# Hybrid encoder trunk on eight cores: order of the opening loads, place of the diagonal-block build, and a pairwise wait in the first projection

### What is the reference?

```python
h = rms_norm(x, norm_g)
proj = h @ w_in                       # 1024 x 2816
q, k, v, g_attn, u_conv, g_conv = jnp.split(proj, SPLITS, axis=-1)
attn = windowed_gqa(q, k, v, sink)    # 8 heads x 64, 2 kv heads, |t-s| <= 128
conv = conformer_conv(u_conv, ...)    # GLU, depthwise conv of 31 taps, layer norm, swish
mix = concatenate([attn * silu(g_attn), conv * silu(g_conv)])
y = rms_norm(x + mix @ w_out, final_g)
```

### What was edited?

Three edits. The four operations that build DG move on GpSimd from in front of the weight issues to behind the last of them (`w13`). Unit 1's x is no longer loaded right behind unit 0's: the small constants go ahead of it, and it waits until slice `w2` has landed. And `k` of unit 0 no longer waits for all eight normalized chunks of x, but for each pair of them as it comes to it.

```diff
--- before.py
+++ after.py
@@ -72,9 +72,9 @@
 POOL_FIRST = (
     "w0 w1 w2 w3 w4 w5 w6 w7 w8 w9 w10 w11 w12 w13",
     "",
-    "")
+    "dg0 dg1 dg2 dg3")
 SP_FIRST = (
-    "ldt ldt+1 c",
+    "ldt c ldt+1",
     "",
     "ldt R")
 
@@ -315,7 +315,7 @@
         full = [sem("full%d" % b) for b in range(8)]
         free = [sem("free%d" % b) for b in range(8)]
 
-        s_xt, s_xr, s_xsq, s_ssq, s_newton, s_xsh = sem("xt"), sem("xr"), sem("xsq"), sem("ssq"), sem("newton"), sem("xshift")
+        s_xn0, s_xt, s_xr, s_xsq, s_ssq, s_newton, s_xsh = sem("xn0"), sem("xt"), sem("xr"), sem("xsq"), sem("ssq"), sem("newton"), sem("xshift")
         s_hsh, s_R, s_gat, s_gct = sem("hshift"), sem("R"), sem("ga_tanh"), sem("gc_tanh")
         s_pt, s_den, s_ma = sem("pt"), sem("den"), sem("ma")
         s_y32, s_yb, s_stat = sem("y32"), sem("yb"), sem("stat")
@@ -374,6 +374,8 @@
                             h.dma_start(out=XT[:, 2 * p:2 * p + 2, :].rearrange("p k c -> p (k c)"),
                                         in_=xT_d[0, :, 1024 * p:1024 * p + 1024]).then_inc(s_x0[p], 16)
                     else:
+                        if x == 1:
+                            h.wait_ge(s_w[2], 16)
                         if x >= 2:
 
                             released(h, ("rb", 0 if x == 2 else x - 1, ()))
@@ -424,6 +426,10 @@
             def chunk(stage, c0, x0):
                 P = room(stage)
                 for kc in range(KC):
+                    if stage == ("k", 0, ()) and kc in (0, 2, 4):
+                        t.wait_ge(s_xn0, kc // 2 + 1)
+                    elif stage == ("k", 0, ()) and kc == 6:
+                        released(t, ("rb", 0, ()))
                     m = t.matmul(P, lhsT=weight(kc, c0, 128), rhs=xn_of(stage[1], kc, x0, 512),
                                  start=(kc == 0), stop=(kc == KC - 1))
                 m.then_inc(full[use[stage][0]], 1)
@@ -449,7 +455,7 @@
             t.wait_ge(s_memset, 3)
             for kind, x, ix, _ in pe_walk:
                 stage = (kind, x, ix)
-                if first_proj.get(x) == stage:
+                if x and first_proj.get(x) == stage:
 
                     released(t, ("rb", x, ()))
                 for n in first_use.get(stage, ()):
@@ -799,6 +805,8 @@
                                                    op0=ALU.mult, op1=ALU.mult)
                     if ix[0] == 3:
                         o.then_inc(release(rb), 1)
+                    elif x == 0:
+                        o.then_inc(s_xn0, 1)
                 elif kind in ("gad", "gcd"):
                     src = (kind[0:2], x, ix)
                     to = SGA[:, ix[0], :] if kind == "gad" else SGC[:, ix[0], :]
@@ -962,13 +970,6 @@
             g.memset(onesb[:], 1.0).then_inc(s_memset, 1)
             g.memset(VP[:, :, :, 64:65], 1.0).then_inc(s_memset, 1)
             g.iota(Di, pattern=[[1, 128]], base=0, channel_multiplier=-1).then_inc(s_iota, 1)
-            g.wait_ge(s_const["id32"], 16)
-            g.wait_ge(s_const["dww"], 16)
-            for q in range(4):
-                g.tensor_tensor(out=DG[:, 4 * q:4 * q + 4, :, :].rearrange("p c m o -> p (c m) o"),
-                                in0=id32.unsqueeze(1).to_broadcast([128, 32, 32]),
-                                in1=dww[:, 32 * q:32 * q + 32].unsqueeze(2).to_broadcast([128, 32, 32]),
-                                op=ALU.mult).then_inc(s_dg, 1)
 
             for kind, x, ix, _ in pool_walk:
                 if kind == "w":
@@ -988,6 +989,14 @@
                     else:
                         g.dma_start(out=Wo[:, 2 * (x - 10):2 * (x - 10) + 2, :].rearrange("p k c -> p (k c)"),
                                     in_=wout_d[x - 10, :, :]).then_inc(s_w[x], 16)
+                elif kind == "dg":
+                    if x == 0:
+                        g.wait_ge(s_const["id32"], 16)
+                        g.wait_ge(s_const["dww"], 16)
+                    g.tensor_tensor(out=DG[:, 4 * x:4 * x + 4, :, :].rearrange("p c m o -> p (c m) o"),
+                                    in0=id32.unsqueeze(1).to_broadcast([128, 32, 32]),
+                                    in1=dww[:, 32 * x:32 * x + 32].unsqueeze(2).to_broadcast([128, 32, 32]),
+                                    op=ALU.mult).then_inc(s_dg, 1)
                 elif kind == "yp":
                     c = ix[0]
                     g.wait_ge(s_y32, 4 * x + c + 1)
```

### What does the profiler show before the change?

One profiled execution on the slowest core, in us unless ns is written; L12 is line 12 of the kernel. 1 busy time (PEld: TensorE's weight loads), 2 busy tenths in 40 slices (PEclk: granted clock), 3 DMA queues, 4 the chain that ended last, 5 costly groups with the idle time before them and its releaser, 6 DMA issues.

```text
span 1225.4 us, 28718 instructions; the slowest of 8 cores (1214.6 to 1225.4 us)
## 1 busy us (share of the span) xinstructions
PE 1147.1 (94%) x9548; PEld 554.5 (45%) x9548; DVE 853.8 (70%) x1610; ACT 699.8 (57%) x1029; POOL 288.3 (24%) x410
## 2 busy tenths in 40 slices
PE   1798999999999999999999999999999999999875
PEld 0444444444444444454444444444444444444432
DVE  4445676858677695868678695867769576777686
ACT  3245475746566575656647565564666556564662
POOL 4001131312213131222213122221312222131233
PEclk9999899999999999999999999999999999999997
DMA  6992415235342523435252333525233352514404
GB/s 177 195 186 73 108 71 145 84 138 125 121 125 105 146 92 130 125 128 141 101 158 105 109 103 138 142 96 151 104 115 97 138 142 104 143 36 141 139 2 171
DMA packets 61487, 148.60 MB, mean 121 GB/s; under 512 B 7456, under 2 KB 40480, under 8 KB 59168
## 3 DMA queue, kind: packets, MB, share of 16 engines
q1 hardware_dynamic: 58752, 138.75, 36.6%
q0 software_dynamic: 2016, 7.87, 4.1%
q10 hardware_dynamic: 576, 0.15, 0.1%
HBM read 85.66 MB, written 33.55 MB: 97 GB/s over the span
## 4 chain that ended last, share of the span: by engine, by line
PE 82%; DVE 5%; issue 5%; DMA 3%; POOL 3%; ACT 1%; DVEq 0%; ACTq 0%; POOLq 0%
PE ps L438 18%; PE ps L572 18%; PE ps L427 17%; PE ps L539 10%; PE ps L489 5%; PE ps L508 5%; PE ps L519 3%; PE ps L480 2%; DMA sb_Wp<-w_in 2%; DVE sb_T L929 2%; POOL sb_MA L1017 1%; PE ps L528 1%; DMA sb_MTC<-dww 1%; DVE sb_T L941 1%; PE ps L551 1%
## 5 line engine op out<-in xcount | busy, mean ns | idle before, releaser
L427 PE MATMUL ps<-sb_XN,sb_Wp 128*128 128x512 bf16 x1152 | 269.2, 381 | 0.0
L676 ACT ACTIVATE sb_PT<-ps 128x1024 bf16<-128x1024 f32 x188 | 191.0, 1020 | 100.7 <-PE ps L508 99.4
L438 PE MATMUL ps<-sb_XN,sb_Wp 128*128 128x512 bf16 (+1 forms) x1024 | 237.1, 375 | 0.4 <-ACT sb_TH L660 0.4
L841 DVE TENSOR_TENSOR sb_PT<-sb_PT,sb_ET 128x1024 bf16<-128x1024 bf16 x192 | 143.3, 764 | 73.2 <-ACT sb_PT L676 73.2
L1017 POOL TENSOR_TENSOR sb_MA<-sb_TO,sb_SGA 128x256 bf16<-128x256 f32 x128 | 97.9, 765 | 363.3 <-DVE sb_TO L855 357.0
L427 PEld LDWEIGHTS ps<-sb_XN,sb_Wp 128*128 128x128 bf16 x1152 | 107.4, 98 | 129.7 <-issue 13.9
L438 PEld LDWEIGHTS ps<-sb_XN,sb_Wp 128*128 128x128 bf16 x1024 | 92.6, 98 | 104.5 <-issue 12.7
L949 DVE TENSOR_TENSOR sb_XTOK<-ps,sb_XTOK 128x1024 f32<-128x1024 f32 x60 | 73.4, 1223 | 92.6 <-PE ps L572 92.4
L572 PE MATMUL ps<-sb_Wo,sb_MTA 128*128 128x512 bf16 x512 | 132.8, 382 | 1.2 <-DVE sb_XT L949 0.9
L572 PE MATMUL ps<-sb_Wo,sb_MTC 128*128 128x512 bf16 x512 | 132.3, 381 | 0.0
L489 PE MATMUL ps<-sb_Wp,sb_XN 128*128 128x512 bf16 x512 | 121.7, 382 | 5.5 <-ACT sb_QT L648 5.5
(11 more groups left out here) (99 smaller groups left out, 1484.1 us busy)
## 6 DMA issues: line engine op xcount, KB each, us to landing
sb_R<-sb_HB SPq DMA_DIRECT2D x256, 135.0 KB, 3.1
sb_XT<-xT SPq DMA_DIRECT2D x15, 2048.0 KB, 8.5
sb_XTOK<-xtok SPq DMA_DIRECT2D x60, 512.0 KB, 3.4
y<-sb_XTOK SPq DMA_DIRECT2D x60, 512.0 KB, 2.7
sb_Wp<-w_in POOLq DMA_DIRECT2D x9, 512.0 KB, 25.3
sb_XT<-xT SPq DMA_DIRECT2D x4, 512.0 KB, 8.3
sb_R<-xT SPq DMA_DIRECT2D x1, 2048.0 KB, 16.7
sb_Wo<-w_out POOLq DMA_DIRECT2D x4, 512.0 KB, 29.7
```

Source lines behind the costliest of these rows:

```text
L427: m = t.matmul(P, lhsT=weight(kc, c0, 128), rhs=xn_of(stage[1], kc, x0, 512), start=(kc == 0), stop=(kc == KC - 1))
L438: m = t.matmul(out, lhsT=weight(kc, c0, 128), rhs=x, start=(kc == 0), stop=(kc == KC - 1))
L676: a.activation(out=PT[:, i % 2, kb, :, :], in_=PSA[:, b:b + 2, :], func=AF.Exp, scale=0.125, bias=kbias[:, kcol:kcol + 1] if edge else 0.0 ...
L841: v.tensor_tensor(out=PT[:, i % 2, kb, :, :], in0=PT[:, i % 2, kb, :, :], in1=ET[:, kb, :, :], op=ALU.mult).then_inc(s_pt, 1)
```

### How long did it take before?

| | before |
|---|---|
| time, median of 3 | 1225.36 us (1223.37 to 1225.65) |
| profiled execution: span of the slowest core | 1225.4 us |
| spans of the eight cores | 1214.6 to 1225.4 us |
| PE busy | 1147.1 us (94%) |
| VectorE (DVE) busy | 853.8 us (70%) |
| ScalarE (ACT) busy | 699.8 us (57%) |
| GpSimd (POOL) busy | 288.3 us (24%) |
| share of the chain of waits: PE | 82% |

### Faster or slower?

The edit cost 1.2% of the run time.

The changed kernel takes 1240.09 us (median of 4, 1239.52 to 1240.64) against 1225.51 us; the ratio is 1.0122, with an interval from 1.0107 to 1.0136. It is 14.6 us slower: the direction was forecast, the size was not (1229, at most 1233).

A forecast was written before the change was run, and what follows sets the result against it. The opening was taken to bound the kernel, PE having no stall of note after 54.6 us. Unit 1's x at 39 us plus 19 us put its key projection at 58, 3.5 later; forecast 1229 us, between 1224 and 1233.

The forecast's parts named there:

- The opening decides; the end moves with the start of unit 1's key projection.: Opening: PE has no stall of note after 54.6 us; unit 1's key projection was to start at 58 us, 3.5 later.
- Because PE sums unit 1's squares ahead of unit 0's first projection, a late x of unit 1 stalls PE and makes the pairwise wait worthless.: PE order in the opening: unit 1's squares precede unit 0's first projection, so the pairwise wait buys nothing.
- The third slice lands at 25 us, unit 1's x at 39.: Opening loads: issue at 12 us, 3 to start and 10 for three slices; then 14 us for unit 1's x.
- From there 19 us to unit 1's key projection.: PE after unit 1's x: squares and sum 4.6, key and value projections 5.9, four gated pairs 8.5 us.
- The diagonal blocks fall near 56 to 64 us and cost PE at most a microsecond.: GpSimd's moved blocks: near 56 to 64 us they can hold up VectorE, for at most a microsecond on PE.

### Why the prediction had the direction and missed the size

- *The opening decides; the end moves with the start of unit 1's key projection.* Right. On core 4 that start moved by 70.7 - 55.7 = 15.0 us and the span by 1238.2 - 1223.0 = 15.2 us. From there to the end it took 1166.3 to 1167.7 us on the eight cores after the change and 1166.8 to 1171.0 before; the longest of these is core 2 before, the slowest core of that execution.
- *Because PE sums unit 1's squares ahead of unit 0's first projection, a late x of unit 1 stalls PE and makes the pairwise wait worthless.* Right. The projection started at 46.85 us, 20 us after its x was normalized. In the old load order, too, the kernel took 1219.26 us (one execution) without the pairwise wait and 1219.06 with it.
- *The third slice lands at 25 us, unit 1's x at 39.* Too early by 4 and 3 us on the slowest core: the slices were issued at 14.35 rather than 12, the third was in at 29.15, 14.8 us later where 13 was reckoned (3 of them a guess with no row behind it), and x at 42.07. The load itself took 12.9 us where 14 was reckoned. On four of the eight cores the step held: the third slice was in at 24.9 to 25.9 and x by 38.2 to 38.8.
- *From there 19 us to unit 1's key projection.* Right without the collision of the next point: it was 18.6 us on the one core that the blocks missed, and with the diagonal blocks held back until the root was done 20 us, from 42.4 to 62.6.
- *The diagonal blocks fall near 56 to 64 us and cost PE at most a microsecond.* This step failed, and it is the large one. They came at 51.17 us, because unit 2's x, for which GpSimd waits with the last four slices, had landed by 49.05, only 7 us behind unit 1's. The prediction does not work out its 56; the 16.3 us of an x load beside a full queue of slices, behind x at 39, would give 55. But the two x loads were issued 0.4 us apart, and the next five slices waited for unit 1's x and were issued only at 42.5. Until then the x loads took 57% of that core's DMA engines and the slices 44%, and to 49 us 69% and 30%; beside the full queue of the kernel before it was 36% and 65%. That this is what brought unit 2's x so early is read from the traces and was not tried. At 51.17 VectorE stood in the middle of unit 1's inverse root, and one operation of it took 8.22 us instead of 0.35. PE waited 7.17 us for it, not one, and then lost some 2 us to a lower granted clock. The start of that root had also moved, from 28.8 to 46.6 us on the same core, so a block build that had a free place near 48 us in the old load order met it. With the blocks held back the kernel took 1232.48 us, 3.5 above the forecast of 1229.

The main cause of the measured outcome is the late x of unit 1, worth 13.4 us, and the second, of more than half its weight (7.6 us), that it set the root under the diagonal blocks; the early slices gave back 6.4 us. In runs:

| kernel | us | step |
|---|---|---|
| before | 1225.5 | |
| blocks behind the slices, x early, pairwise wait | 1219.1 | -6.4 |
| and x behind the third slice, blocks held until the root is done | 1232.5 | +13.4 |
| blocks not held: the changed kernel | 1240.1 | +7.6 |

The steps sum to 14.6 us. Of the three edits the move of the diagonal blocks alone was a gain, the load order cost 13.4 + 7.6 = 21 us, and the pairwise wait moved nothing that was measured. The 13.4 us still hold a little of the collision: with the blocks held until the root is done one copy was held, and it took 20.1 us from x to unit 1's key projection where the one core without any hold took 18.6. What the late x costs with the diagonal blocks in their old place, in front of the slices, was not run.

The Trainium skill, page "SBUF — State Buffer", section "Who interferes with whom", says that VectorE and GpSimd hold a pair of ports as an exclusive lock: a VectorE operation with two SBUF inputs meets a GpSimd operation that reads SBUF, and one with a single SBUF input, outside the two-port modes, does not. The trace agrees for these two kinds of operation: the root's two-input operation was held for 8.22 us, and the normalization, whose second input lies in PSUM, ran in 5.36 us with the blocks beside it and without them. But casts of the root, with a single SBUF input, were held too (7.92 us on core 0); the rule fits these only if they ran in a two-port mode, which no run here shows. By that rule the hold should be looked for wherever GpSimd's operations and a chain of small VectorE operations can come to the same time.

### What carries over to other kernels?

Before a load is put off, look for the first stage, in the order of each engine, that reads it: here PE summed unit 1's squares before its first projection for unit 0, and a load that looked like the next unit's was in fact the next thing needed. When a block of GpSimd work is moved, its new time hangs on the waits in front of it; work out that time again for the changed loads, and ask which small VectorE operations stand there. One added wait that orders the two was worth 7.6 us.

### What did the runs show of the hardware?

- A hold by GpSimd can last longer than one of its operations. In the changed kernel one VectorE operation waited through all four block operations (8.22 us against 7.52 in sum on core 4, 7.92 to 8.34 against 7.5 on the seven cores where it happened). In the profile it begins 0.3 to 0.6 us ahead of the first of them, and what holds it until then is open. In the kernel before, the same four operations let single VectorE operations through between them, one each on its slowest core:

```profile
16.96 7.65 POOL L968 TENSOR_TENSOR sb_DG<-sb_MTC 128x1024 bf16<-128x1024 f32 x4 [15.47 <-DMA sb_MTC<-dww]
17.02 1.99 DVE L734 TENSOR_TENSOR sb_NP<-sb_RM 128x128 f32<-128x128 f32 x1
19.12 1.81 DVE L736 SCALAR_TENSOR_TENSOR sb_NP<-sb_NP,sb_PV 128x128 f32<-128x128 f32 x1
21.03 1.81 DVE L739 SCALAR_TENSOR_TENSOR sb_RM<-sb_NP,sb_RM 128x128 f32<-128x128 f32 x1
22.95 1.75 DVE L913 CAST sb_PV<-sb_RM 128x128 bf16<-128x128 f32 x1
```

  What decides between the two was not tried.
- Whether a core was held at all hung on a microsecond of timing. On core 2, whose root ended at 47.9 and whose blocks began at 48.86, nothing was lost to it, and that core ended at 1224.3 us; on core 1, with x within 0.3 us of core 2's, the blocks began at 47.98, one operation was held for 8.05 us, and the core ended at 1234.4 us. A single core that stands apart in the view of the cores is worth a timeline of its own.
